# Sixteen operand sums of the x projection, on GpSimd instead of VectorE

### What does this kernel compute?

```python
h = rms_norm(x, norm_g) * (1.0 + scale[:, None]) + shift[:, None]
u = h @ w_in
z_s, xbc, dt_raw, q_raw, u_c, u_s, u_w, g_raw, z_a = split_cols(u)
...
xpad = jnp.concatenate([conv_buf.astype(xbc.dtype), xbc], axis=1)
conv = lax.conv_general_dilated(xpad, conv_w[:, None, :], (1,), 'VALID', ...) + conv_b
u = jax.nn.silu(conv)
```

### What does the change do?

The sixteen sums for steps 2 to 7 (`x_sum`, VectorE) are taken out of VectorE's loop, and GpSimd does them with its own `hidden_sum_of` and `weight_sum`, between its copies of the tail. One semaphore counts all sums; TensorE waits for that one. Two sums of step 4 change places in the order.

```diff
-        SUM_ORDER += [("w", 3, m) for m in (1, 2, 4, 3)]
+        SUM_ORDER += [("w", 3, m) for m in (1, 2, 4, 3)] + [("h", 2, m) for m in (1, 2, 3, 4)] + [("h", 3, 1)]
+        SUM_ORDER += [("w", 4, 1), ("w", 4, 2), ("w", 4, 3), ("h", 3, 2), ("h", 3, 3), ("w", 4, 4), ("h", 3, 4)]
+        SUM_ORDER += [("h", 4, m) for m in (1, 2, 3, 4)]
         SUMMED = {key: n + 1 for n, key in enumerate(SUM_ORDER)}
...
             tail_rows(0)
+            pool.wait_ge(s_xproj, XP[1, 5])
+            for m in (1, 2, 3):
+                hidden_sum_of(2, m)
+            pool.wait_ge(s_xproj, XP[1, 3])
+            hidden_sum_of(2, 4)
+            pool.wait_ge(s_kv_stored, 16 * 13)
+            pool.wait_ge(s_blocks, 1)
+            hidden_sum_of(3, 1)
             tail_of(2)
+            arrived(pool, G_X2)
+            pool.wait_ge(s_xproj, XP[3, 5])
+            weight_sum(4, 1)
+            weight_sum(4, 2)
+            pool.wait_ge(s_xproj, XP["sample", 1])
+            weight_sum(4, 3)
+            pool.wait_ge(s_xproj, XP[3, 3])
+            hidden_sum_of(3, 2)
+            hidden_sum_of(3, 3)
+            pool.wait_ge(s_xproj, XP[3, 4])
+            weight_sum(4, 4)
+            hidden_sum_of(3, 4)
             tail_of(3)
+            pool.wait_ge(s_xproj, XP[5, 5])
+            for m in (1, 2, 3):
+                hidden_sum_of(4, m)
+            pool.wait_ge(s_xproj, XP[5, 3])
+            hidden_sum_of(4, 4)
             tail_rows(1)
...
-                if j in (2, 6):
-                    dve.wait_ge(s_xproj, XP[prev, 5])
-                    for m in (1, 2, 3):
-                        x_sum("h", (2, 4)[j // 6], m)
-                if j == 4:
-                    arrived(dve, G_X2)
-                    dve.wait_ge(s_xproj, XP[3, 5])
-                    x_sum("w", 4, 1)
-                    x_sum("w", 4, 2)
-                    dve.wait_ge(s_xproj, XP["sample", 1])
-                    x_sum("w", 4, 3)
-                    dve.wait_ge(s_xproj, XP[3, 3])
-                    for m in (2, 3, 4):
-                        x_sum("h", 3, m)
...
-                    if j in (2, 6):
-                        dve.wait_ge(s_xproj, XP[prev, 3])
-                        x_sum("h", (2, 4)[j // 6], 4)
-                    if j == 4:
-                        x_sum("w", 4, 4)
...
-                if j == 3:
-                    dve.wait_ge(s_blocks, 1)
-                    x_sum("h", 3, 1)
...
                 if m in (4, 5, 6, 7):
-                    if e:
-                        pe.wait_ge(s_xsum, XS["w", 4, mine])
-                    else:
-                        pe.wait_ge(s_sums, SUMMED["w", 3, mine])
+                    pe.wait_ge(s_sums, SUMMED["w", 3 + e, {4: 4, 5: 1, 6: 2, 7: 3}[m]])
                 if m in (3, 5, 6, 7):
-                    if n:
-                        pe.wait_ge(s_xsum, XS["h", n, mine])
-                    else:
-                        pe.wait_ge(s_sums, SUMMED["h", 0, mine])
+                    pe.wait_ge(s_sums, SUMMED["h", n, {3: 4, 5: 1, 6: 2, 7: 3}[m]])
```

More of the change, by code:

```diff
@@ L359, in build_layer @@
         s_xsT = sem('xsT')
-        s_xsum = sem('xsum')
         s_xtok = sem('xtok')
@@ L426, in build_layer @@
         SUM_ORDER += [("w", 2, m) for m in (1, 2, 4)] + runs(2) + [("w", 2, 3)] + runs(3) + runs(4) + runs(5) + runs(6) + runs(7)
-        SUM_ORDER += [("w", 3, m) for m in (1, 2, 4, 3)]
+        SUM_ORDER += [("w", 3, m) for m in (1, 2, 4, 3)] + [("h", 2, m) for m in (1, 2, 3, 4)] + [("h", 3, 1)]
+        SUM_ORDER += [("w", 4, 1), ("w", 4, 2), ("w", 4, 3), ("h", 3, 2), ("h", 3, 3), ("w", 4, 4), ("h", 3, 4)]
+        SUM_ORDER += [("h", 4, m) for m in (1, 2, 3, 4)]
         SUMMED = {key: n + 1 for n, key in enumerate(SUM_ORDER)}
-        XS_ORDER = [("h", 2, m) for m in (1, 2, 3, 4)] + [("h", 3, 1), ("w", 4, 1), ("w", 4, 2), ("w", 4, 3)]
-        XS_ORDER += [("h", 3, 2), ("h", 3, 3), ("h", 3, 4), ("w", 4, 4)] + [("h", 4, m) for m in (1, 2, 3, 4)]
-        XS = {key: n + 1 for n, key in enumerate(XS_ORDER)}
         XP, XA, XD = {}, {}, {}
@@ L872, in hidden_sum_of @@
             def hidden_sum_of(n, m):
-                one, two = (hT3[:, :, 512 * n + 256 * x:512 * n + 256 * x + 256] for x in range(2))
+                at = (0, 512, 512, 0, 512)[n]
+                one, two = (hT3[:, :, at + 256 * x:at + 256 * x + 256] for x in range(2))
                 S = hsums[n]
@@ L885, in hidden_sum_of @@
                     x, y, op = one[:, 4:8], S[2], ALU.subtract
-                nc.gpsimd.tensor_tensor(S[m], x, y, op).then_inc(s_sums, 1)
+                if n >= 3 and m == 3:
+                    x, y = (v.rearrange("p (c k) t -> p c k t", k=2) for v in (x, y))
+                    nc.gpsimd.tensor_tensor(e1_third, x, y, op).then_inc(s_sums, 1)
+                else:
+                    nc.gpsimd.tensor_tensor(S[m], x, y, op).then_inc(s_sums, 1)
             def weight_sum(g, m):
@@ L2189, in x_product @@
                 out = bank({2: c, 4: b, 7: b}.get(m, a), 0, 256)
-                mine = {3: 4, 4: 4, 5: 1, 6: 2, 7: 3}.get(m)
                 if m in (4, 5, 6, 7):
-                    if e:
-                        pe.wait_ge(s_xsum, XS["w", 4, mine])
-                    else:
-                        pe.wait_ge(s_sums, SUMMED["w", 3, mine])
+                    pe.wait_ge(s_sums, SUMMED["w", 3 + e, {4: 4, 5: 1, 6: 2, 7: 3}[m]])
                 if m in (3, 5, 6, 7):
-                    if n:
-                        pe.wait_ge(s_xsum, XS["h", n, mine])
-                    else:
-                        pe.wait_ge(s_sums, SUMMED["h", 0, mine])
+                    pe.wait_ge(s_sums, SUMMED["h", n, {3: 4, 5: 1, 6: 2, 7: 3}[m]])
                 for k in range(4):
```

### What does the profiler show before the change?

The page is one execution under the profiler, slowest core; times in us unless marked ns, Lnnn a source line. Parts: engine busy times, 40 slices in busy tenths (PEclk is TensorE's granted clock), DMA queues, the critical chain, the costliest instruction groups (busy, mean ns, idle before and its releaser), DMA issues. The chain is left out here.

```text
span 901.3 us, 20074 instructions
## 1 busy us (share of the span) xinstructions
PE 834.6 (93%) x8505; PEld 547.3 (61%) x8505; DVE 528.8 (59%) x1097; ACT 360.1 (40%) x735; POOL 254.2 (28%) x212
## 2 busy tenths in 40 slices
PE   4999999999999999998999998879999999899787
PEld 2457998877788565666455555544656564554543
DVE  2145752378698445548334456887877868576501
ACT  4041002012122354455332346864765565455513
POOL 2049878340000142345111100146111031203011
PEclk9999999999999999999999998888999999999999
DMA  9942346534020000305655226410020010102102
GB/s 309 350 160 100 116 172 240 218 136 153 1 72 23 7 1 0 94 1 179 253 168 161 84 93 185 143 36 2 15 72 26 14 62 13 62 2 71 61 2 94
DMA packets 45412, 89.06 MB, mean 99 GB/s; under 512 B 4389, under 2 KB 26077, under 8 KB 43211
## 3 DMA queue, kind: packets, MB, share of 16 engines
q1 hardware_dynamic: 38202, 54.94, 18.7%
q0 software_dynamic: 6080, 31.79, 10.1%
q10 hardware_dynamic: 1040, 1.05, 0.4%
HBM read 75.49 MB, written 16.40 MB: 102 GB/s over the span
## 5 line engine op out<-in xcount | busy, mean ns | idle before, releaser
L2160 PE MATMUL PS<-W,hT 128*128 128x512 f32 x256 | 113.0, 594 | 0.5 <-DVE W L1779 0.5
L1080 POOL TENSOR_TENSOR Q<-Q,U 128x512 f32<-128x512 f32 x16 | 20.3, 1269 | 269.9 <-DVE U L1980 269.9
L1946 DVE CUSTOM_DVE_ANT_0 PS<-PS,consts 128x640 f32<-128x640 f32 (+5 forms) x96 | 77.4, 837 | 31.9 <-PE PS L2572 31.6
L2160 PEld LDWEIGHTS PS<-W,hT 128*128 128x128 f32 x256 | 47.9, 190 | 56.3 <-issue 55.0
L1391 ACT ACTIVATE hT<-PS,small 128x128 f32<-128x128 f32 (+7 forms) x64 | 47.0, 740 | 50.1 <-DVE small L1946 47.3
L2539 PE MATMUL PS<-U,Y 128*128 128x512 f32 x128 | 63.4, 629 | 0.8 <-ACT OTb L1398 0.8
L2539 PE MATMUL PS<-U,Q 128*128 128x512 f32 x128 | 58.8, 598 | 0.0
L1391 ACT ACTIVATE T<-PS,small 128x640 f32<-128x640 f32 (+4 forms) x64 | 41.7, 661 | 32.5 <-DVE small L1946 32.2
L1962 DVE STREAM_TRANSPOSE hT<-hT 128x1024 f32<-128x1024 f32 (+6 forms) x29 | 42.4, 1483 | 2.0 <-ACT hT L1391 1.8
L2539 PEld LDWEIGHTS PS<-U,Q 128*128 128x128 f32 x128 | 23.6, 190 | 30.4 <-issue 30.4
L2539 PEld LDWEIGHTS PS<-U,Y 128*128 128x128 f32 x128 | 23.7, 197 | 29.2 <-issue 28.1
(11 more groups left out here) (540 smaller groups left out, 1862.9 us busy)
## 6 DMA issues: line engine op xcount, KB each, us to landing
W<-in_w_in SPq DMA_DIRECT2D x4, 2048.0 KB, 7.8
W<-in_w_ada SPq DMA_DIRECT2D x7, 1024.0 KB, 16.2
U<-in_x_prompt SPq DMA_DIRECT2D x8, 512.0 KB, 10.6
W<-in_w_ada SPq DMA_DIRECT2D x2, 2048.0 KB
U<-in_state_win_kv POOLq DMA_DIRECT2D x8, 512.0 KB
W<-in_x_prompt SPq DMA_DIRECT2D x8, 512.0 KB, 3.3
out_y_prompt<-W SPq DMA_DIRECT2D x8, 512.0 KB, 3.1
out_new_win_sample<-in_state_win_kv POOLq DMA_DIRECT2D x1, 4032.0 KB, 24.1
```

The lines of the kernel that those rows point to most:

```text
L1080: nc.gpsimd.tensor_tensor(Q3[:, i, :], Q3[:, i, :], spare, ALU.add).then_inc(s_added, 1)
L1946: ins = nc.vector.tensor_tensor_reduce(x, x, strip(u), 1.0, -NEG, ALU.add, ALU.min, sneg_m[u % 2][:, m:m + 1])
L2160: ins = nc.tensor.matmul(bank(z_bank(u)), hT3[:, k, i * P:(i + 1) * P], w, start=(k == 0), stop=(k == KT8 - 1))
```

### How fast was the old version?

| | before |
|---|---|
| time, median of 3 (lowest, highest) | 903.08 us (893.93, 908.40) |
| profiled execution: time, span | 903.08 us, 901.3 us |
| granted TensorE clock, mean | 0.978 of full speed |
| PE busy | 834.6 us, 93% |
| DVE busy | 528.8 us, 59% |
| ACT busy | 360.1 us, 40% |
| POOL busy | 254.2 us, 28% |
| convolution's multiply-adds, L1588 on DVE | 48 x 752 ns |
| products of the stage, L2209 on PE | 448, mostly 379 ns each |

### What was predicted before the run?

The prediction took TensorE to bound the kernel where the change acts, between 187 and 297 us. It summed 903.1 + 4.5 + 0.5 = 908 us, range 899 to 915.

### Faster or slower?

Run time went up by 0.53%.

| | before | after |
|---|---|---|
| time, median of 22 runs each | 899.89 us | 905.15 us |
| lowest, highest | 892.49, 908.40 us | 897.44, 912.46 us |
| ratio after to before, 95% interval | | 1.0053 (1.003 to 1.0078) |
| profiled execution: time, span | 903.08, 901.3 us | 903.27, 901.5 us |
| granted TensorE clock, mean | 0.978 | 0.983 |

The kernel is slower by about half a per cent: 0.0053 x 899.9 = 4.8 us, with an interval of 2.7 to 7.0 us. The two medians lie 5.3 us apart; the ratio goes by the executions in the fast state alone, which leaves out three of after, above 911 us. The first three runs of before had a median of 903.08 us, 3.2 us above that of all 22.

What follows compares the result with a forecast made beforehand.

Steps and rivals of the forecast that it cites:

- What bounds the stage: Between 187 and 297 us: TensorE bounds the kernel; freeing VectorE of sixteen additions returns at most some tenths of a microsecond.
- The exclusion: GpSimd and VectorE exclude each other: about one VectorE instruction of two SBUF operands passes per GpSimd sum of 2.4 us.
- The step that was incomplete: Convolution of step 3 beside step 4's sums: its steps, 0.75 us each, read two SBUF operands and are held.
- The estimate of 259 to 261 us: Convolution of step 3, meeting four GpSimd sums: estimated end 259 to 261 us instead of 254.7.
- The delay of the releasing addition: Step 4: the VectorE addition releasing TensorE at 261.34 us moves by 3.5 to 5.5 us; TensorE stalls that long.
- The lateness of the sums: GpSimd's sums themselves coming late: adds 0 to 1 us.
- The clock: A lower granted clock after TensorE's stall: adds 0 to 2 us.
- the expected loss of 5.0 us: Whole kernel: the terms 4.5 and 0.5 us added to 903.1 us, giving 908 us.
- The slack elsewhere: Sums for steps 2 and 6 have slack: several products lie between a buffer's release and its next reader.
- The base: Time before the change from which the forecast was summed: 903.1 us.

### Why the prediction came out as it did

**The main cause.** In step 4 of the projection GpSimd's additions of SBUF operands hold VectorE's convolution of the step before; four of its instructions took 2.27, 2.33, 2.77 and 2.37 us where they take 0.55, 0.31, 0.75 and 0.28 us alone. An addition that stands behind them in VectorE's order came 3.90 us later, TensorE waited 3.76 us for it and started the product that needs it 3.90 us later, and the work right behind took 1.38 us more while the granted clock was low (0.50 at first). Together that is 5.28 us on the timeline; the timed runs give 1.0053, 4.8 us. With only the seven sums of step 4 put back on VectorE the kernel took 897.0 us, 0.9978 of before (interval 0.9948 to 1.0007), so the cause lies in these seven. With zeros written by GpSimd in their place, in about the same time, the wait is gone too (896.7 us), so the cause is not that GpSimd is slow: it lies in what the zeros leave out, the reads of SBUF together with the adding.

**What bounds the stage.** It was said that TensorE bounds it and that taking 19.5 us off VectorE can give back some tenths of a microsecond at most. That held: TensorE's visible waits for VectorE there came to 0.3 us before. The kernel with the seven sums back on VectorE and the one with zeros in their place are at 0.998 and 0.997 of before, with intervals that include 1, and in their profiled executions the stage took 110.53 and 110.40 us against 110.52 us before.

**The exclusion.** It was said, from a VectorE addition of 2.57 us beside GpSimd's sums, that about one VectorE instruction of two SBUF operands passes per sum. The timeline of after shows this alternation, one to one. The Trainium skill, SBUF — State Buffer, section "SBUF: two separate sides", says that VectorE and GpSimd share one pair of ports as an exclusive lock, which VectorE takes for two SBUF inputs only against a GpSimd instruction that reads SBUF. The trace agrees: beside GpSimd's zeros such a step took 0.75 us, beside its sums 2.77 us.

**The step that was incomplete.** The prediction held only the convolution's steps of two operands to be stopped. The tap that comes first in each half reads one tensor from SBUF (and two factors for each partition), and was stopped as well: 2.27 us instead of 0.55 us, and 2.33 instead of 0.31 us for the short one. Two of the four sums were spent on these. The estimate of 259 to 261 us for the end of the convolution's first half still held, 259.6 us on before's scale (262.24 us less 2.64 us), because one instruction per sum passes whichever it is.

**The sizes.** The delay of the releasing addition was put at 3.5 to 5.5 us, and 4.5 us went into the sum; it measured 3.9 us. The lateness of the sums was put at 0 to 1 us and is nil: with the releasing addition moved ahead in VectorE's order, and all sixteen sums on GpSimd, the product that needs it does not wait at all. The clock was put at 0 to 2 us; it measured 1.39 us for the first eight products. Lateness and clock together entered the sum with 0.5 us, though the middles of their two ranges make 1.5 us. The delay was thus put 0.6 us too high and the rest 0.9 us too low, and that the expected loss of 5.0 us comes so near to the measured 4.8 us is in part luck: two misses cancel. The time alone would not have told much, as the forecast of 899 to 915 us also holds the 899.9 us of no change; what bears out the mechanism is the wait and its path on the timeline.

**The slack elsewhere.** It was said that the sums for steps 2 and 6 have slack. VectorE is held beside them too (three convolution steps took 6.26 us instead of 2.33 us), and no loss comes of it: with only nine sums on GpSimd, the eight for steps 2 and 6 and one for step 4 that is done ahead of the other seven, TensorE's products wait for nothing but 0.5 us of ScalarE and 1.5 us without a releaser, both as before.

**The base.** 908 us was reckoned from 903.08 us, the median of three runs; 22 runs have 899.89 us. The distance came out nearly right, the level was 3 us too high.

### What carries over to other kernels?

- Before moving additions from VectorE to GpSimd, look at what VectorE does meanwhile: moving a sum of 1.22 us took 1.22 us off VectorE and put up to 2.1 us of standing still on it, for each that met its SBUF work. Its busy time was the same before and after.
- A hold costs where a result that another engine needs stands behind it in the order. Moving that one result ahead (263.2 instead of 267.4 us) removed the wait of 3.76 us and the lower clock behind it. A wait of 1.99 us came up in its place, for the next results that still stood behind the held work, so 2.1 of the 5.3 us stayed.
- Where two profiles have equal spans, compare the stage between marks on both timelines: here 5.28 us were lost in the stage, and a lower clock farther on in the execution of before (0.89 against 0.97 from 540 to 660 us) hid most of it.

### What did the runs show of the hardware that was not expected?

- A VectorE instruction that reads one tensor from SBUF can be held too. The TENSOR_SCALAR of 128x512 took 2.27 us beside a GpSimd sum and 0.84 us beside GpSimd's zeros, against 0.55 us alone; the one of 128x64 2.33, 1.02 and 0.31 us. An addition with one operand in PSUM was not held: it took 0.42 us at 243.28 us, in the middle of a GpSimd sum, as it did elsewhere.
- The held instructions of one operand work at twice the pace. From 64 to 512 columns TENSOR_SCALAR grows by (0.55 - 0.31) / 448 = 0.54 ns for each column, the convolution step of two operands by (0.752 - 0.279) / 448 = 1.06 ns. The Trainium skill, SBUF — State Buffer, section "SBUF: two separate sides", says that a VectorE instruction in a mode that uses both ports takes the lock against any GpSimd instruction. The trace agrees in what it can show: the pace is twice that of the others, and the hold is there beside zeros too (0.84 us instead of 0.55 us). In which mode the instruction ran is not in the trace.
- GpSimd seems to be held in return, by less: sums that started while a VectorE step was still under way took up to 2.80 us instead of 2.36 us.
